# Encoder layer on eight cores: first token tiles ahead of the step size parameters, first weight block ahead of the fifth token tile

### What is the reference?

```python
h = rms_norm(x, norm_w)                      # x: (8, 2048, 1024)
proj = h @ w_in                              # w_in: (1024, 6144)
u_a, z_a, q, k, v, z_b, g = split(proj)
q, k = rope_partial(rms_norm(q), pos), rope_partial(rms_norm(k), pos)
attn = merge(dilated_band_attention(q_p, k, v, window, dilation) for three patterns)
y_b = (attn * silu(z_b)) @ w_proj_attn
# state space branch: dt = exp(log_dt); A = exp(lam * dt); B scaled by (A - 1) / lam
y_s = gelu(bidir_s5(u_a, lam_re, lam_im, log_dt, b_re, b_im, c_re, c_im, d))
y_a = (glu(y_s @ w_glu + b_glu) * silu(z_a)) @ w_proj_ssm
out = x + (sigmoid(g_a) * y_a + sigmoid(g_b) * y_b) @ w_out
```

### What does the change do?

On ScalarE the loads are put in another order, and the exponential of the step size stands behind the second tile's inverse root. On TensorE tile 0 is turned ahead of the parameters, and on VectorE tiles 0 and 1 are normalised ahead of the parameters' arithmetic. SyncE issues the first block of `WAf` ahead of tile 4, which waits for the first normalised tile. Some semaphores are merged; with that, the first product of each half of the gate weights waits for two blocks of `wg` in place of one.

```diff
@@ sync_program
         for i in range(1, 4):
             load_x(i)
+        load_wa0(Y, 0)
         load_x(4)
         for blk in range(5):
-            load_wa0(Y, blk)
+            if blk:
+                load_wa0(Y, blk)
@@
-            Y.dma_start(out=M.wg[n][:], in_=wg_d[i]).then_inc(S("d_wg%d" % n), 16)
+            Y.dma_start(out=M.wg[n][:], in_=wg_d[i]).then_inc(S("d_wg%d" % (n % 2)), 16)
@@ gpsimd_program
-        G.memset(M.zst[:], 0.0).then_inc(S("zst"), 1)
+        step(G.memset(M.zst[:], 0.0))
...
-        G.wait_ge(S("zst"), 1)
@@ tensor_program
-        T.wait_ge(S("d_ll"), 64)
+        T.wait_ge(S("d_id"), 16)
+        x_tile(0)
+        T.wait_ge(S("d_ll"), 48)
         T.wait_ge(S("dt_exp"), 1)
         for ri in range(3):
...
-        ins.then_inc(S("ll_tr"), 1)
-        x_tile(0)
+        ins.then_inc(S("par_tr"), 1)
...
-                        T.wait_ge(S("d_wg%d" % wi), 16)
+                        T.wait_ge(S("d_wg%d" % (wi % 2)), 32)
@@ scalar_program
-        A.dma_start(out=M.identf[:], in_=dr["c_identf"]).then_inc(S("d_ll"), 16)
-        A.dma_start(out=M.ident[:], in_=dr["c_ident"]).then_inc(S("d_ll"), 16)
+        A.dma_start(out=M.ident[:], in_=dr["c_ident"]).then_inc(S("d_id"), 16)
         for ri, nm in enumerate(("ssm_lam_re", "ssm_lam_im")):
...
+        A.dma_start(out=M.identf[:], in_=dr["c_identf"]).then_inc(S("d_ll"), 16)
...
-        A.wait_ge(S("d_dt"), 16)
-        A.activation(out=M.LL[:, 2, :, :]..., in_=M.ldt[:]..., func=AF.Exp).then_inc(S("dt_exp"), 1)
         A.wait_ge(S("eps"), 1)
         for i in (0, 1, 2):
             x_square(i)
             x_log(i)
             x_rstd(i)
+            if i == 1:
+                A.wait_ge(S("d_dt"), 16)
+                A.activation(out=M.LL[:, 2, :, :]..., in_=M.ldt[:]..., func=AF.Exp).then_inc(S("dt_exp"), 1)
@@ vector_program
         V.memset(M.eps[:], EPS).then_inc(S("eps"), 1)
-        V.wait_ge(S("ll_tr"), 1)
+        V.wait_ge(S("d_normw"), 16)
+        x_norm(0)
+        x_norm(1)
+        V.wait_ge(S("par_tr"), 1)
         V.tensor_copy(out=M.LRI[:], in_=ps[0][:, 0:64]...).then_inc(S("lri"), 1)
...
-        V.wait_ge(S("d_normw"), 16)
-        x_norm(0)
-        x_norm(1)
```

More of the change, by code:

```diff
@@ L789, in tensor_program @@
                 T.transpose(ps[1][:, 0:24], M.brow[:], identf[0:24, 0:24])
-                T.transpose(ps[1][0:16, 32:64], M.drow[:], identf[0:32, 0:32]).then_inc(S("bias_tr"), 1)
+                T.transpose(ps[1][0:16, 32:64], M.drow[:], identf[0:32, 0:32]).then_inc(S("par_tr"), 1)
             if i in (4, 5):
@@ L796, in tensor_program @@
                                           M.Br[k // 2][:, k % 2, h:2033 + h:16], identf[0:16, 0:16])
-                ins.then_inc(S("b_tr"), 1)
+                ins.then_inc(S("par_tr"), 1)
             if LAG <= i < LAG + 16:
@@ L803, in tensor_program @@
                     T.wait_ge(S("d_wqk"), 112)
-                    T.transpose(ps[3][:, 0:2], M.wrow[:], identf[0:2, 0:2]).then_inc(S("w_tr"), 1)
+                    T.transpose(ps[3][:, 0:2], M.wrow[:], identf[0:2, 0:2]).then_inc(S("par_tr"), 1)
                 T.wait_ge(S("x_evA"), i - LAG + 1)
@@ L1148, in scalar_program @@
         A.preload_act_table_set("natural_log_exp_and_others")
-        A.wait_ge(S("d_dt"), 16)
-        A.activation(out=M.LL[:, 2, :, :].rearrange("a d (b p) -> a d b p", b=2),
-                     in_=M.ldt[:].unsqueeze(3).broadcast_to([16, 2, 2, 64]), func=AF.Exp).then_inc(S("dt_exp"), 1)
         A.wait_ge(S("eps"), 1)
@@ L1156, in scalar_program @@
             x_rstd(i)
+            if i == 1:
+                A.wait_ge(S("d_dt"), 16)
+                A.activation(out=M.LL[:, 2, :, :].rearrange("a d (b p) -> a d b p", b=2),
+                             in_=M.ldt[:].unsqueeze(3).broadcast_to([16, 2, 2, 64]), func=AF.Exp).then_inc(S("dt_exp"), 1)
         def u_evac(pt, n):
@@ L1388, in norm_weights @@
                    ALU.mult).then_inc(S("kw"), 1)
-            V.wait_ge(S("w_tr"), 1)
+            V.wait_ge(S("par_tr"), 5)
             V.tensor_copy(out=M.wcol[:], in_=ps[3][:, 0:2]).then_inc(S("kw"), 1)
@@ L1453, in vector_program @@
             if i == 3:
-                V.wait_ge(S("bias_tr"), 1)
+                V.wait_ge(S("par_tr"), 2)
                 V.tensor_copy(out=M.dT[:], in_=ps[1][0:16, 32:64])
@@ L1457, in vector_program @@
             if i in (4, 5):
-                V.wait_ge(S("b_tr"), i - 3)
+                V.wait_ge(S("par_tr"), i - 1)
                 V.tensor_copy(out=M.Braw[:, i - 4].rearrange("p (d a) h -> p d a h", d=2),
```

### What does the profiler show before the change?

One profiled execution on the slowest core, in us unless ns is written; L12 is line 12 of the kernel. 1 busy time (PEld: TensorE's weight loads), 2 busy tenths in 40 slices (PEclk: granted clock), 3 DMA queues, 4 the chain that ended last, 5 costly groups with the idle time before them and its releaser, 6 DMA issues.

```text
span 816.2 us, 18457 instructions; the slowest of 8 cores (803.8 to 816.2 us)
## 1 busy us (share of the span) xinstructions
PE 703.9 (86%) x5785; PEld 401.0 (49%) x5785; DVE 522.3 (64%) x921; ACT 412.7 (51%) x842; POOL 430.6 (53%) x813
## 2 busy tenths in 40 slices
PE   1546799899898899799878987999998998998986
PEld 1424556544555556565554555656443443444432
DVE  2479869896799679858976978644733433342442
ACT  4488665775678467847864455626421220220220
POOL 0089999988999999999997775000000000000000
PEclk9999999999999699999999999978999999999999
DMA  6957636861754577647914292236902402304204
GB/s 166 230 176 133 98 33 95 210 107 38 101 71 85 80 110 101 122 64 103 122 53 157 78 181 66 65 106 190 364 2 74 132 1 82 126 0 129 78 1 154
DMA packets 108663, 87.45 MB, mean 107 GB/s; under 512 B 78336, under 2 KB 93016, under 8 KB 106712
## 3 DMA queue, kind: packets, MB, share of 16 engines
q1 hardware_dynamic: 80088, 65.27, 29.4%
q0 software_dynamic: 25504, 16.52, 16.8%
q10 hardware_dynamic: 2976, 4.49, 1.7%
HBM read 83.66 MB, written 33.54 MB: 144 GB/s over the span
## 4 chain that ended last, share of the span: by engine, by line
PE 71%; DVE 9%; ACT 7%; issue 6%; DMA 4%; SPq 2%; ACTq 1%; DVEq 0%
PE ps L317 70%; ACT PT L1273 2%; DVE xnb L1348 2%; DMA WAf<-w_in 1%; DMA ldt<-ssm_log_dt 1%; SPq L376 1%; DVE ps L1342 1%; ACT rden L1251 1%; ACT rden L1250 1%; DVE qbf L1342 1%; SPq L392 1%; DVE nst L1355 1%; DMA out<-xres 1%; DMA zal<-za_d 1%; DVE PT L1342 1%
## 5 line engine op out<-in xcount | busy, mean ns | idle before, releaser
L317 PE MATMUL ps<-WA,xnT 128*128 128x128 bf16 (+1 forms) x1024 | 157.7, 308 | 21.2 <-DVE qbf L1342 15.2
L317 PEld LDWEIGHTS ps<-WA,xnT 128*128 128x128 bf16 x1024 | 78.1, 100 | 91.9 <-issue 43.7
L317 PE MATMUL ps<-xnT,wg 128*128 128x512 bf16 x512 | 115.7, 379 | 0.1
L1335 ACT ACTIVATE sga<-ps,bias 128x512 f32<-128x512 f32 x32 | 22.0, 687 | 135.8 <-PE ps L317 135.7
L1273 ACT ACTIVATE PT<-ps 128x1024 bf16<-128x1024 f32 (+2 forms) x64 | 61.2, 957 | 38.2 <-PE ps L317 38.2
L317 PEld LDWEIGHTS ps<-xnT,wg 128*128 128x128 bf16 x512 | 50.1, 98 | 60.7 <-issue 0.6
L527 POOL TENSOR_TENSOR PRD<-M,NEWR 128x128 f32<-128x128 f32 x127 | 66.6, 524 | 5.9 <-POOL NEWR L527 0.4
L317 PE MATMUL ps<-QKT 64*128 64x128 bf16 (+3 forms) x624 | 49.7, 286 | 20.0 <-ACT PT L1273 16.3
L1342 DVE TENSOR_TENSOR PT<-PT,s_band 128x1024 bf16<-128x1024 bf16 (+2 forms) x64 | 52.4, 819 | 22.5 <-ACT PT L1273 21.6
L317 PE MATMUL ps<-wo,mixT 128*128 128x512 bf16 x256 | 55.9, 379 | 10.8 <-DVE mixT L1342 10.8
L527 POOL TENSOR_TENSOR SUM<-PRD,SX 128x64 f32<-128x64 f32 x128 | 58.7, 459 | 5.8
(11 more groups left out here) (195 smaller groups left out, 1516.6 us busy)
## 6 DMA issues: line engine op xcount, KB each, us to landing
xin<-x SPq DMA_DIRECT2D x16, 512.0 KB, 9.3
xres<-x SPq DMA_DIRECT2D x16, 512.0 KB, 4.2
out<-xres SPq DMA_DIRECT2D x16, 512.0 KB, 4.8
VA<-vtok SPq DMA_DIRECT2D x64, 64.0 KB, 4.1
wg_d<-w_in POOLq DMA_DIRECT2D x4, 1024.0 KB, 10.8
za_d<-zas ACTq DMA_DIRECT2D x16, 256.0 KB, 2.5
zal<-za_d SPq DMA_DIRECT2D x16, 256.0 KB, 4.5
wg<-wg_d SPq DMA_DIRECT2D x4, 1024.0 KB, 16.4
```

The lines of the kernel that those rows point to most:

```text
L317: return T.matmul(out, lhsT, rhs, start=start, stop=stop, skip_group_check=True)
L1335: A.activation(out=M.sga[n % 2][:], in_=pt[:], func=AF.Sigmoid, bias=M.bgate[:, k:k + 1]).then_inc(S(kind), 1)
```

### How fast was the old version?

| what | value |
|---|---|
| time, median of 3 runs | 819.24 us (819.0 to 826.0) |
| span of the profiled execution (it has no time of its own beside it) | 816.2 us, cores 803.8 to 816.2 |
| PE / DVE / ACT / POOL busy | 703.9 / 522.3 / 412.7 / 430.6 us |
| chain that ended last, by engine | PE 71%, DVE 9%, ACT 7%, issue 6%, DMA 4%, SPq 2% |
| products of `xnT` with the gate weights `wg` | 512, idle just before them 0.1 us in all |
| DVE busy in 37 to 50 us, in 62 to 90 us | 4.61 of 13.0, 26.51 of 28.0 us |
| PE busy in 110 to 150 us | 38.63 of 40.0 us |

### What was expected?

The prediction took the opening to be bound by waits for the step size and loads, with DMA engines idle; removing 4 us of that idle time gave 819.2 - 4 = 815.2 us, range 812 to 818.5.

### Faster or slower?

Change in run time: -0.49%.

| | kernel before | kernel after |
|---|---|---|
| median, 20 runs each, us | 822.98 | 817.31 |
| ratio of the times | | 0.9951, 95% interval 0.9927 to 0.9975 |
| profiled execution, time and span, us | -, 816.2 | 813.5, 812.4 (cores 800.2 to 812.4) |
| mean span of the eight cores in the profile, us | 811.8 | 806.6 |

The three runs ahead of the prediction had given 819.24 us for the kernel before; over 20 runs it is 822.98 us. The medians are over all 20 executions, while the ratio leaves out those that a slower state of the chip lengthened. The ratio on 819.24 us is a gain of 4.0 us, between 2.0 and 6.0 us.

What follows compares the result with a forecast made beforehand.

Steps and rivals of the forecast that it cites:

- The gap and its filling: Opening: DMA engines run dry from 13.5 to 19.5 us, about 5.1 us unused; earlier tiles and first weight block fill it.
- Waits for it before it goes on: Opening: VectorE, 4.61 us busy of 13, waits for the last weight block, which should land some 4 us earlier, near 45 us.
- fed by this landing: After the opening: nearly full VectorE (26.5 of 28 us), then TensorE (38.6 of 40 us), both depend on the last weight block.
- At most 5.1 us, and I count 4 of it: Opening: idle time of the DMA engines that the change removes, with no bytes saved.
- Fills the gap until tile 4 follows: Opening: the first weight block, queued right behind tile 3, occupies the idle DMA engines until tile 4 is issued.
- x_norm(0) should start near 12 us: Opening: first tile's normalisation starts some 3.5 us earlier, with norm weights queued behind that tile landing at 9.7 us.
- The joined waits on the gate weights should cost nothing: Gate products: waiting for two weight blocks adds no time, as those products had 0.1 us of idle time.
- The stages should shift as a block: All behind the opening moves with the last weight block's landing, some 4 us earlier: 819.2 - 4 = 815.2 us.
- The sum: Whole kernel: 4 us gained in the opening, nothing lost at the gate waits, 819.2 - 4 = 815.2 us.

### Why was the prediction right or wrong?

**The gap and its filling were right.** The prediction said that the DMA engines run dry behind the first tiles, since tile 4 and all that is queued behind it waits for the first normalised tile, and ScalarE waits for the step size before it; and that filling this gap brings the later loads earlier. The main cause of the measured outcome is this: the unused time of the DMA engines from 12 to 21 us falls from 4.5 to 0.2 us (mean of the cores), so the later loads come earlier, tile 6 (the seventh token tile) by 4.5 us (37.1 to 32.6 us) and the last weight block by 6.5 us (48.3 to 41.8 us); VectorE's last cast of the first weights to bf16 is done 6.3 us earlier (54.9 to 48.6 us), and the kernel ends 0.49% earlier. It is shown by halves: with the first weight block alone issued ahead of tile 4 the kernel took 0.9947 of the time before, with the tiles alone ahead of the parameters 0.996.

**"Waits for it before it goes on", of VectorE and the last weight block, with all behind "fed by this landing", was a step that failed.** VectorE was idle for 8.4 us between 37 and 50 us on the slowest core before, but only 1.04 us of that was a wait for the weight block; the rest was a wait for ScalarE's part of the tiles (4.55 us of it for tile 7). After the change no core waits for the block at all: it landed 0.3 to 3.0 us before VectorE's first cast. What sets the casts is the landing of tile 6: the normalisation of tile 7 starts 8.6 us after it on every core, before and after, as ScalarE squares tile 6, takes the parameters' exponential and sine with two table loads of 1.28 us each, and squares tile 7 in between; and after the change the last cast ends 16.0 us after it on every core, with either half alone too. Had the last weight block alone come earlier, some 1.8 us could have been gained by these rows (an estimate: before the change the last cast ended 17.8 us after tile 6 landed, in the mean of the cores, against those 16.0). That the tiles stand in the same queue and moved with it was luck for the sum.

**"At most 5.1 us, and I count 4 of it" was mis-sized.** The 5.1 us were the idle time in one gap, on one core. Between 3 us and the landing of the last block the engines' unused time fell from 7.9 to 0.7 us (mean of the cores; where the share passes 1, the excess is taken off); 4.5 us of the 7.9 lay in the gap, the rest was spread over the opening. On the other side an unchanged opening moves by 2 us between executions: the last cast was done at 54.9 us in the kernel before, and at 52.8 us in a run of it with the gate waits joined. Over both such runs, and over two with the changed opening (48.6 and 49.2 us), the opening gained 5.0 us at the last cast, a quarter more than the 4 us counted; 4.0 us of it is the landing of tile 6, and most of the rest the wait for the weight block that went.

**"Fills the gap until tile 4 follows", of the first weight block, missed that the two edits fill the same gap.** Each alone brings the last cast 6.3 and 5.5 us earlier, both together 6.3 us. What the second one issues earlier runs into the loads of the state input matrix, during which the engines move 118 to 143 GB/s on one core with a share of about 1, and SyncE's next issue is held for 6.1 us in place of 2.2 (mean of the cores). Tile 4 itself lands 3 us later than before (23.6 us against 20.6), as it now stands behind the weight block; with the tiles alone it landed at 16.8 us. With that matrix cut to 512 bytes a row, the stretch went (241 GB/s from 18 to 21 us in place of 111, mean of the cores; tile 5 landing at 20.0 us in place of 28.2). Tile 6 then landed at 29.3 us, and at 31.2 us with the block alone, where both had been at 32.6: at this load the matrix takes what the second edit saves. The last weight block came only 2.5 us earlier, since the loads then waited for the tiles; so the matrix is not shown to set its landing by itself. Each of these is one execution.

**"x_norm(0) should start near 12 us" was too late.** It started at 10.1 us in the mean of the cores, in place of 14.9. The estimate took 9.7 us as the bound of tile 0's landing, from the load queued behind it; tile 0 lands at 5.6 us, and the square waits only for ScalarE's table load. Little hung on it: tile 4, whose buffer it frees, was issued 4.7 us earlier and landed later all the same.

**"The joined waits on the gate weights should cost nothing" was the other step that failed.** It was argued from 0.1 us of idle time ahead of those products. But that idle time is measured with a wait for one block, and the wait after the change is for two. In the kernel before, the second block landed after the first product had started on six of the eight cores, by 0.9 to 2.8 us (on the slowest core at 579.2 us against 578.3), and 0.2 and 0.8 us ahead of it on the other two: 1.3 us of waiting in the mean, which could have been read. After the change the first gate product comes 1.1 us later behind the projections (step 0.50 to 1.63 us, mean of the cores). With the semaphores apart it is 0.51 us, and in the kernel before with them joined 1.78 us, where the kernel took 1.0026 of its time (1.0001 to 1.0052).

**"The stages should shift as a block"**, VectorE first and then TensorE, held only roughly. On the slowest core after the change the chain runs over the scan on GpSimd from 190 to 486 us, a path that the prediction did not have; the scan starts 5.5 us earlier with the opening (194.7 to 189.2 us), so the shift gets through. By the same pairs of runs, of the 5.0 us at the last cast 4.1 us were left at the start of the scan, and where that 0.9 us went was not followed.

**The sum** came out near the measurement, in part by luck: 5.0 us of opening in place of 4, and 1.1 us of waiting in place of none, are errors of opposite sign and give 3.9 us; with the 4.1 us at the scan it is 3.0 us. The ratio on 819.24 us is 4.0 us (2.0 to 6.0), which holds both. The level was the larger uncertainty: the kernel before stood at 819.24 us in three runs and at 822.98 us in twenty.

### What carries over to other kernels?

A load that ends last on the chain may do so by little: read how long its user waits for it alone, here 1.04 of 8.4 us of idle time, and what the user waits for next, here another load of the same queue. Two edits that fill the same gap of a queue share one gain: after the first, look for what the queue meets next, here a slow load and then the chain of tiles, before counting the second. A wait that is joined with another has the slack of the later of the two; read that one's landing, not the idle time ahead of the instruction. A gap seen on one core in one execution is an estimate: with openings that move by 2 us between runs, two executions and all cores are the least that a figure of 5 us needs.

### What did the runs show of the hardware?

The DMA engines' busy share does not tell what they move: on one core of the changed kernel a share of 1.07 stood beside 118 GB/s at 18 to 21 us, and the same share beside 342 GB/s at 30 to 33 us. In the slow stretch, on the changed kernel's slowest core, the 8 KB packets that fill 16 partitions took 0.97 us each from 18 to 24 us, and the 4 KB packets beside them, token tiles' rows for the most part, 0.51 us, against 0.17 us from 28 to 32 us. The Trainium skill, "SBUF — State Buffer", section "Door 1: The DMA port swizzle", says that a load's rate depends on how many of the 16 ports its partitions reach, and that partitions 0 to 15 reach four, with 104 GB/s measured for them at 1 MiB. The trace agrees in size: 111 GB/s in the mean of the cores from 18 to 21 us, with other loads mixed in; no run here spread the same bytes over more partitions, so the ports themselves are not shown.
